# A two-block network in split float32: second projection in another block order, compressed layer with tokens stationary, and an end by tile

## What was changed

Five things. The front blocks run in the order 2, 3, 1, and block 0 ("front_a") and all gates blocks are cut into pieces put between the small products. The compressed layer holds the tokens (hi beside lo, 66 columns) stationary and streams hi and lo weights together as 256 columns; four small products with a stacked identity then add the parts and transpose. Index heads are issued two at a time into three PSUM banks, over the causal part of the keys only (128 and 256). ScalarE's sigmoid and tanh there become exponentials with a reciprocal on VectorE; four of eight selection rounds run ahead of the pair loop; the split of front unit 3 runs ahead of the norm's squares and inverse root. At the end, the last two units of `down2` go tile by tile, and the final norm, in fewer dependent steps, goes by tile and by half row on VectorE and ScalarE.

```diff
-... ("front", 8, 4, "act"), ("front_rest", 1, 1, "act"), ("cmp", 2, 0, ""), ("gates", 8, 4, "act"), ...
+... ("front", 6, 3, "act"), ("cmp_k", 1, 0, ""), ("front_rest", 1, 1, "act"), ("cmp_v", 1, 0, ""),
+    ("front_a", 2, 1, "act"), ("gates", 8, 4, "act"), ...
+FRONT_BLOCKS = (2, 3, 1)
+INDEX_BANK = (6, 4, 5)
 # VectorE
             final_rows("final1", x_sb, 1, s_fin)
+            split_lo(U0["front"] + 3)
             link(inverse_rms("mix2"))
 ...
-            for j in range(3, 8):
-                split_lo(U0["front"] + j)
-            split_lo(U0["front_rest"], n=8 * 192)
-            presplit("cmp")
+            split_lo(U0["front"] + 4)
+            split_lo(U0["front"] + 5)
+            split_lo(U0["cmp_k"])
 ...
-                link(V.tensor_tensor(t1, y, y, ALU.mult))
-                link(V.scalar_tensor_tensor(t1, t1, -0.5, var, ALU.mult, ALU.mult))
-                ins = V.scalar_tensor_tensor(y, t1, 1.5, y, ALU.add, ALU.mult)
+                link(V.tensor_tensor(e, g, y, ALU.mult))
+                ins = V.scalar_tensor_tensor(y, e, 1.5, y, ALU.add, ALU.mult)
 # TensorE
-                for j in range(16):
-                    for pn, (xp, wq) in enumerate(PASSES):
-                        ins = MM(bank(6, 30 * n, 30 * n + 30), wp[wq][:, P * j:P * j + P],
-                                 (x2h, x2l)[xp][:, 480 * n + 30 * j:480 * n + 30 * j + 30], ...)
+                for j in range(16):
+                    at = 966 * n + 60 * j
+                    ins = MM(ps[0:66, 7, 256 * n:256 * n + 256].rearrange("p (z n) -> p z n", z=2), m_hi[:, at:at + 66],
+                             both_halves(us)[:, :, P * j:P * j + P], start=j == 0, stop=j == 15)
+            def index_products(h):
+                if h:
+                    pe.wait_ge(s_rl, h - 1)
+                for T, (lo, hi) in enumerate(CAUSAL):
+                    for q in (h, h + 1):
+                        r = slice(32 * (q % 4), 32 * (q % 4) + 32)
+                        c0 = S * (8 + q // 4) + P * T
+                        ins = MM(bank(INDEX_BANK[q % 3], lo, hi), TT[r, c0:c0 + P], TT[r, 11 * S:11 * S + hi - lo],
+                                 start=True, stop=True)
 ...
+            cmp_products(0)
+            block_unit(U0["front_rest"], ..., before={4: index_inputs})
+            index_products(0)
+            cmp_products(1)
+            index_products(2)
+            front_a_piece(0)
+            index_products(4)
+            front_a_piece(1)
+            cmp_hidden()
+            index_products(6)
+            front_a_piece(2)
+            queries(5, C_QB)
+            front_a_piece(3)
+            queries(6, C_QB + 256)
+            front_a_piece(4)
+            cmp_kv()
+            front_a_piece(5)
+            keys(4, C_KS)
+            front_a_piece(6)
+            cmp_logits()
+            front_a_piece(7)
+            keys(7, C_KW)
+            gate_piece(0)
+            pe.wait_ge(s_clm, 1)
+            pair_logits(0)
 ...
+TOP_STEPS = {0: 1, 1: 1, 2: 1, 3: 1}
+TOPS_AHEAD = 4
+PIECES = {0: (1, 0), 1: (2, 1), 2: (2, 1), 3: (2, 0), 7: (2, 0), 11: (2, 0)}
 # end, VectorE
-            add_to_x("down2", 16, 0)
-            add_to_x("down2", 16, 1)
-            link(inverse_rms("final2"))
-            final_rows("final2", xn, 2, s_fin)
+            for T in range(2):
+                for nb in range(2):
+                    last_add(T, nb)
+                    last_gamma(T, nb)
+                last_rows(T)
 # end, TensorE
-                     between=lambda: up_flip(7, 0))
+                     between=lambda: up_flip(7, 0), by_tile=True)
```

More of the change, by code:

```diff
@@ L36 @@
         ("a_gu", 22, 11, "dve"), ("a_down", 11, 2, "dve"), ("kv", 6, 3, "act"), ("q", 4, 2, "act"),
[L37 to L38 removed]
+        ("b_out", 4, 2, "dve"), ("b_gu", 22, 11, "dve"), ("b_down", 11, 2, "dve"), ("front", 6, 3, "act"),
+        ("cmp_k", 1, 0, ""), ("front_rest", 1, 1, "act"), ("cmp_v", 1, 0, ""), ("front_a", 2, 1, "act"),
+        ("gates", 8, 4, "act"), ("branch_a", 2, 2, "dve"),
         ("branch_b", 2, 2, "dve"), ("out2", 4, 2, "dve"), ("up2", 16, 8, "act"), ("down2", 16, 2, "dve")]
@@ L219, in bank, with both @@
             return ps[:, b, lo:hi]
+        def both(t, cols, lo, n=512):
+            return t[:, 0:2 * cols].rearrange("p (t n) -> p t n", t=2)[:, :, lo:lo + n]
         def pair_banks(q, lo=0, hi=512):
@@ L330, in _ @@
             job_loop("b_gu", 2, 5)
-            for name in ("b_down", "front"):
-                job(name)
+            job("b_down")
+            for j in range(6):
+                row = 2 * FRONT_BLOCKS[j // 2] + j % 2
+                load(U0["front"] + j, 0, A["front"][row * P:row * P + P, :])
+            load(U0["cmp_k"], 0, A["cmp"][0:P, :])
             load(U0["front_rest"], 0, A["front_rest"], 8 * 192)
-            for name in ("cmp", "gates", "branch_a", "branch_b", "out2"):
+            load(U0["cmp_v"], 0, A["cmp"][P:2 * P, :])
+            for j in range(2):
+                load(U0["front_a"] + j, 0, A["front"][j * P:(j + 1) * P, :])
+            for name in ("gates", "branch_a", "branch_b", "out2"):
                 job(name)
@@ L662, in _ @@
             enter_norm("final1", "b_down", "mix2", [(GCOL["norm_mix_2"], a_hi)], "front")
+            split_hi(U0["front"] + 3)
             act.wait_ge(s_fin, 1)
@@ L665, in _, with front_block @@
             squares("mix2", x_sb, 1)
[L666 to L681, removed]
-            act.preload_act_table(ACT.Exp)
[L684 to L690, removed]
+            act.preload_act_table(ACT.Exp)
+            def front_block(job, b, done, col, n=512):
+                act.wait_ge(s_mm, done)
+                empty_group(G0[job] + b, both(front, W_FRONT, col, n), "front", hi=n)
             def index_relu(h):
@@ new lines, in _ @@
+            f0 = U0["front"]
+            front_block("front", 0, f0 + 2, 512 * FRONT_BLOCKS[0])
+            split_hi(f0 + 4)
+            split_hi(f0 + 5)
+            front_block("front", 1, f0 + 4, 512 * FRONT_BLOCKS[1])
+            split_hi(U0["cmp_k"])
+            act.wait_ge(s_peT, 1)
+            A_(peT, bank(4, 0, 32), ACT.Copy).then_inc(s_pec, 1)
+            split_hi(U0["front_rest"], n=8 * 192)
+            x2_hi(0)
+            x2_hi(1)
+            front_block("front", 2, f0 + 6, 512 * FRONT_BLOCKS[2])
@@ L703, in _ @@
             index_relu(3)
-            act.wait_ge(s_cmpp, 1)
[L705 to L708, removed]
+            act.wait_ge(s_gact, emptied(G0["front_rest"], "act"))
+            A_(gb.rearrange("p (t n) -> p t n", t=2), both(front, W_FRONT, C_GB, 24), ACT.Exp, scale=-1.0)\
+                .then_inc(s_gbe, 1)
+            index_relu(4)
+            index_relu(5)
@@ new lines, in _ @@
+            act.wait_ge(s_uarg, 1)
+            A_(gth, ga2, ACT.Exp, scale=-2.0).then_inc(s_tanh, 1)
+            split_hi(U0["gates"])
+            index_relu(6)
+            index_relu(7)
+            q_copy(12, ch(TT, 4, 2), 5, HD ** -0.5)
+            q_copy(13, ch(TT, 6, 2), 6, HD ** -0.5)
+            act.wait_ge(s_cmpp, 1)
+            A_(kcmpT, bank(7, 0, 30), ACT.Copy)
+            A_(vcmp, bank(7, 128, 256), ACT.Copy).then_inc(s_cmpc, 1)
+            split_hi(U0["gates"] + 1)
+            q_copy(14, ch(TT, 12, 2), 4, 1.0)
@@ L710, in gate_block @@
+            front_block("front_a", 0, U0["front_a"] + 2, 0)
+            q_copy(15, ch(TT, 14, 2), 7, 1.0)
+            split_hi(U0["gates"] + 2)
+            act.wait_ge(s_clm, 1)
+            A_(pc_v, pc_v, ACT.Exp).then_inc(s_cex, 1)
             def gate_block(b):
@@ L1113, in _, with x2_lo @@
                         ins = V.tensor_tensor(dst, src, pe_, ALU.add)
[L1114 to L1127, removed]
+                ins.then_inc(s_x2p, 1)
+            def x2_lo(n):
+                dve.wait_ge(s_x2h, n + 1)
+                V.tensor_tensor(x2(n, 1), x2_tokens(n), x2(n, 0).bitcast(fp32), ALU.subtract).then_inc(s_x2, 1)
+            dve.wait_ge(s_pec, 1)
+            x2_assemble(0)
+            x2_assemble(1)
+            x2_lo(0)
+            split_lo(U0["front_rest"], n=8 * 192)
+            x2_lo(1)
+            split_lo(U0["cmp_v"])
+            dve.wait_ge(s_gact, emptied(G0["front"] + 2, "act"))
+            V.tensor_scalar(wi.rearrange("p (t n) -> p t n", t=2), both(front, W_FRONT, C_WI, 8), (8 * 32) ** -0.5, None,
+                            ALU.mult).then_inc(s_wi, 1)
+            split_lo(U0["front_a"])
             def index_sum(h):
                 dve.wait_ge(s_rl, h + 1)
[L1132 to L1136, removed]
+                dve.wait_ge(*((s_ac, h) if h else (s_wi, 1)))
+                for T, (lo, hi) in enumerate(CAUSAL):
+                    r = pt[:, 512 * (h % 2) + lo:512 * (h % 2) + hi]
+                    s_ = sc[:, lo:hi]
                     w = wi[:, 8 * T + h:8 * T + h + 1]
@@ L1144, in _, with top_found, top_taken @@
             index_sum(1)
+            split_lo(U0["front_a"] + 1)
+            index_sum(2)
+            index_sum(3)
```

(172 more changed lines are left out.)

240 lines of the change are left out of this document (120 added, 120 removed).

## The computation

```python
def second_block(x, ...):
    h = rmsnorm_2(x, norm_mix)
    proj = h @ w_in                       # 1024 x 4288: queries, keys, values, index heads, gates
    q_a, k_a, v_a, q_i, k_i, w_i, q_b, kv_b, g_b, g_br = jnp.split(proj, split_pts, axis=-1)
    o_a = dsa_mixer(...)                  # index scores: sum over 8 heads of w_i * relu(q_i k_i),
                                          # causal, the top 64 keys of a row; softmax attention over these
    o_b = nsa_mixer(...)                  # compressed tokens, selected blocks and a window; gated by sigmoid(g_b)
    mix = sigmoid(gate_a) * (o_a @ w_branch_a) + sigmoid(gate_b) * (o_b @ w_branch_b)
    x = x + mix @ w_out
    h = rmsnorm_2(x, norm_mlp)
    x = x + jnp.square(jax.nn.relu(h @ w_mlp_in)) @ w_mlp_out
    return rmsnorm_2(x, norm_final)

def compress_blocks(kv, pe, w1, w2):      # once for keys, once for values: 15 blocks x 2 groups = 30 tokens
    blk = ...                             # blocks of 32 positions, stride 16, plus pe: 2048 values a token
    return jax.nn.gelu(blk @ w1) @ w2     # 2048 x 128, then 128 x 64
```

## Baseline

| | |
|---|---|
| measured time | 1043.09 us |
| profiled execution, its own time | 1038.9 us |
| its span on the core | 1036.9 us |
| TensorE busy (matmul) | 991.1 us, 96% of the span |
| TensorE weight load busy | 799.4 us |
| VectorE busy | 578.7 us |
| ScalarE busy | 493.9 us |
| mean granted TensorE clock | 0.977 |
| share of the chain that ended last | TensorE 90%, VectorE 5%, ScalarE 3% |

### Its profile

How to read it: one execution, slowest core, us unless ns; L and a number is a source line. 1 busy time by engine, 2 the same in 40 slices (tenths; PEclk the granted TensorE clock), 3 DMA queues, 4 the chain that set the end, 5 groups by cost and what they waited for, 6 DMA issues and landing times.

```text
span 1036.9 us, 12453 instructions
## 1 busy us (share of the span) xinstructions
PE 991.1 (96%) x4844; PEld 799.4 (77%) x4844; DVE 578.7 (56%) x847; ACT 493.9 (48%) x681; POOL 5.7 (1%) x13
## 2 busy tenths in 40 slices
PE   7999999999999989999999989899898999999995
PEld 5777888888878768888888868777566788888884
DVE  5554765555374454765654464435964766645433
ACT  6654543443364663644443354514667355534331
POOL 0000000000000000000000010000000000000000
PEclk9999999999999999999999999958999999999998
DMA  9615545455445304554546493322232455555541
GB/s 324 211 64 188 198 170 194 179 186 186 180 162 202 123 1 148 178 193 174 199 165 221 162 337 118 117 82 86 84 112 89 159 172 193 167 194 187 193 171 41
DMA packets 25925, 168.78 MB, mean 163 GB/s; under 512 B 2792, under 2 KB 3798, under 8 KB 6679
## 3 DMA queue, kind: packets, MB, share of 16 engines
q1 hardware_dynamic: 24647, 163.57, 44.8%
q0 software_dynamic: 1232, 4.57, 1.2%
HBM read 167.05 MB, written 1.08 MB: 162 GB/s over the span
## 4 chain that ended last, share of the span: by engine, by line
PE 90%; DVE 5%; ACT 3%; issue 1%; DMA 1%; SPq 0%; DVEq 0%; ACTq 0%
PE ps L1317 76%; PE ps L1761 2%; PE ps L1418 1%; PE ps L1600 1%; PE ps L1773 1%; DVE w_lo L805 1%; DMA raw<-in_in 1%; PE ps L1837 1%; PE ps L1919 1%; PE ps L1848 1%; PE ps L1663 1%; PE ps L1867 1%; ACT xn L390 1%; PE ps L1483 1%; PE ps L1492 1%
## 5 line engine op out<-in xcount | busy, mean ns | idle before, releaser
L805 DVE TENSOR_TENSOR w_lo<-raw,w_hi 128x2048 fp32r<-128x2048 f32 (+1 forms) x150 | 342.0, 2286 | 213.8 <-ACT w_hi L381 213.7
L381 ACT ACTIVATE w_hi<-raw 128x2048 fp32r<-128x2048 f32 (+1 forms) x150 | 286.1, 1915 | 191.5 <-DMA raw<-in_down 43.6
L1317 PE MATMUL ps<-w_hi,a_hi 128*128 128x512 f32 (+1 forms) x768 | 243.3, 398 | 9.3 <-DVE w_lo L805 6.7
L1317 PE MATMUL ps<-w_lo,a_hi 128*128 128x512 f32 (+1 forms) x768 | 237.1, 390 | 0.0
L1317 PE MATMUL ps<-w_hi,a_lo 128*128 128x512 f32 (+1 forms) x768 | 236.4, 389 | 0.0
L1317 PEld LDWEIGHTS ps<-w_hi,a_hi 128*128 128x128 f32 x768 | 140.0, 190 | 40.4 <-DVE w_lo L805 7.8
L1317 PEld LDWEIGHTS ps<-w_lo,a_hi 128*128 128x128 f32 x768 | 144.8, 189 | 30.5
L1317 PEld LDWEIGHTS ps<-w_hi,a_lo 128*128 128x128 f32 x768 | 144.6, 189 | 30.6
L1317 PE MATMUL ps<-w_hi,h_hi 128*128 128x512 f32 x304 | 96.2, 397 | 0.0
L1317 PE MATMUL ps<-w_lo,h_hi 128*128 128x512 f32 x304 | 95.5, 395 | 0.0
L1317 PE MATMUL ps<-w_hi,h_lo 128*128 128x512 f32 x304 | 95.4, 395 | 0.0
(11 more groups left out here) (234 smaller groups left out, 821.2 us busy)
## 6 DMA issues: line engine op xcount, KB each, us to landing
raw<-in_a_gu SPq DMA_DIRECT2D x22, 1024.0 KB, 4.8
raw<-in_b_gu SPq DMA_DIRECT2D x22, 1024.0 KB, 4.8
raw<-in_up SPq DMA_DIRECT2D x16, 1024.0 KB, 4.8
raw<-in_down SPq DMA_DIRECT2D x16, 1024.0 KB, 4.8
raw<-in_a_down SPq DMA_DIRECT2D x11, 1024.0 KB, 4.8
raw<-in_b_down SPq DMA_DIRECT2D x11, 1024.0 KB, 4.8
raw<-in_front SPq DMA_DIRECT2D x8, 1024.0 KB, 4.9
raw<-in_gates SPq DMA_DIRECT2D x8, 1024.0 KB, 4.8
```

Source lines behind the costliest of these rows:

```text
L381: A_(ring(w_hi, us)[:, 0:n], ring(raw, us)[:, 0:n], ACT.Copy).then_inc(s_hi, 1)
L805: V.tensor_tensor(ring(w_lo, us)[:, 0:n], ring(raw, us)[:, 0:n], ring(w_hi, us)[:, 0:n].bitcast(fp32), ALU.subtract).then_inc(s_lo, 1)
L1317: ins = MM(ps[:, b + T, 0:wd], chT(parts[ap_], c, T), wp[wp_][:, off:off + wd], start=(c == first and pn == 0), stop=(c == last and pn == 2))
```

## Timing with the edit

The edit saved 3.3% of the run time.

The changed kernel takes 1009.24 us (median of four runs, 1005.83 to 1011.07) where the kernel before takes 1042.92 us. The ratio is 0.9674 with a 95% interval of 0.9642 to 0.9705: faster by 33.7 us.

The account below looks back on a forecast made before the run. The kernel was taken as bound by TensorE nearly everywhere, with small serial work between front projection and pair loop. Terms 23 + 6 + 1 + 3 = 33 us off 1043.1 gave a forecast of 1010 us, range 1002 to 1021.

Parts of the forecast that it names:

- the small work: Between front projection and pair loop, 45.6 us: at most 29 us saved, less 6 us of new waits, net 23.
- New waits: In the shorter small-work stretch: 6 us set against the gain, as VectorE's splits, index sums, GELU and selection must fit.
- projection: Front stretch 610 to 630 us: moving the weight split ahead of an inverse root brings 6 us back.
- pair loop: Loop over head pairs: eight gate pieces moved in cost their 11 us there, but 6.2 us idle may absorb 1.
- end: After the last product, 10.8 us: work by tile should hide 3 to 4 us; 3 entered the sum.
- The form of the compressed products: Compressed layer: 32 products of 256 columns replace 96 of 30 columns, taking 18 us to an estimated 4.
- The pieces among them: Between the small products: front pieces cover waits, saving 3.6 us plus perhaps 1.5 of slow clock behind.
- the index products: Behind the compressed products: index products, in pairs with fewer keys, and logits return to full clock, 15.8 us becoming about 6.

## Review

### Why the prediction was right, and which of its terms were not

The forecast was 1010 us, and 1009.24 was measured; 33 us were to be gained, and the profiles show 33.4. Of these, 31.0 lie in one stretch, from the residual's last transposes at the start of the second projection to the first transposes of the mixed branches (211.8 us before, 180.8 after), and 2.4 behind the last product.

The main cause is the small work between the second projection (front) and the loop over twelve pairs of heads. Up to the first pair's logits the stretch takes 113.4 us before and 69.6 after. Of these 43.8 us, 5.7 come from a wait in the projection and its clock, and 9.5 are seven pieces of the gates blocks that now run inside the loop; the small work gives the other 28.6. New waits in the loop took 6.4 of it back, which leaves 22.2 where the forecast had 23. The other terms came out at 5.7 for 6 (projection), 3.1 for 1 (pair loop) and 2.4 for 3 (end). The mechanism held in the main term; that the sum met the measurement within half a microsecond is in part luck, as one low term made up for three high ones.

The small work's gain has two means. With all of the change but the wide compressed products the stretch is 18.2 us shorter than before, with these products alone 13.0.

- **The form of the compressed products.** The forecast took 18 us of 30-column products down to 4. They take 4.2 and four small products 1. With the old narrow products put back into the changed kernel the stretch grew by 12.8 us; with the wide ones alone put into the kernel before it shrank by 13.0 us (198.8 against 211.8). Narrow products follow one another no faster for their few columns: at full clock in the kernel before, products of 30 columns start 0.111 us apart and products of 192 columns 0.112, both on weights of 128 columns, and the wide ones, 256 columns on weights of 66, start about 0.12 apart. The Trainium skill says in "TensorE: Matmul & The Clock Gate", section "LDWEIGHTS (loading the stationary operand)", that a weight load takes time by its columns. The trace agrees only in part: from 640 to 700 us in the changed kernel the mean record of a load is 108 or 109 ns for 32 columns and 136 for 66, but for 128 columns it is 138 to 140 in the transposes and 185 to 194 in most other products. A third of the products is thus worth some 5.5 us at full clock (96 x 0.111 = 10.7, less 4.2 and 1.0). The rest of the 13 is clock: in the kernel before most of the narrow products started 0.213 us apart at the half level, and in both kernels what stood right behind them ran at that level too.
- **The pieces among them.** The forecast let pieces of one block of the second projection cover the waits between the small products. With the eight pieces put behind the small products the stretch grew by 8.4 us: 4.4 us of waits came back, and the granted clock was 0.50 to 0.54 from 655 to 665 us. With the wide form but the old order, the clock fell to 0.50 after a 2.4 us wait all the same, and half of the index heads, the logits and the start of the gates ran at that level. With the pieces but the narrow products, three of four pairs of index heads and the logits were at full clock. So only with both is the whole run of small products at full clock. Then the index products, the logits and the products for compressed keys and values take some 6 us instead of 15.8 with their waits, as forecast (3.7, 2.0 and 0.6). The pieces have a price: one takes some 1.58 us among small products and 1.38 in a row, 1.6 us for eight.
- **New waits.** Six us were set against the gain. One wait of 4.8 us came, for VectorE ahead of the second pair's logits, and 1.6 us of half clock behind it. The size was right. A weight split and two of the four selection rounds stand in it, as the forecast had it; the index sums and the GELU were done by 669 us, 13 us earlier. VectorE had stood idle 2.53 us for ScalarE's exponential of the compressed logits with this split and these rounds queued behind; another order there was not run.
- **The pair loop.** Here a term was missed: its 6.2 us of idle time was to absorb 1 us of the gate pieces moved into it (eight by the forecast, in fact seven, as one still runs ahead of the first pair's logits). Of the waits, 5.2 us are not there after the change (a weight split 1.9, transposed rows 0.9, 0.8 and 0.7, compressed probabilities 0.7, an emptied bank 0.2); the compressed probabilities' 0.7 lies just ahead of the first pair's logits, so 4.5 count for the loop. From these logits to the end of the stretch it went from 98.4 us with 24 pieces to 111.2 with 31. Seven pieces at 1.36 us are 9.5; of the other 3.3, the new wait with its clock is 6.4, less the 4.5, and 1.4 are three sets of transposes that moved into the loop.
- **The front.** The step that failed is that the earlier weight split brings back 6 us. With the split put back behind the norm's squares and inverse root the stretch grew by only 3.4 us, and TensorE's wait there was 2.9 us, with 2.7 us of half clock behind it, where it had been 4.3 us before and 0.9 was left after the change. The whole gain of the front is nearer to the forecast, about 5.7 us (54.2 us for four blocks and the rest; after the change three blocks, the rest and eight pieces, at the 1.36 us that such a piece takes in an uncut block, add up to 48.5). The difference goes with the inverse root in fewer steps, which the forecast counted for nothing: the chain to this split is 1.3 us shorter with it. The kernel with the split put back differs from the one before in more than the root, so this share is argued from the chain and was not run alone.
- **The end.** Three us were forecast and 2.4 measured: 10.8 became 8.4 us. The order by tile gives 1.8 of it (10.2 with it undone); the other 0.6 is put down to the shorter root.

What was not run alone: the pairing of the index heads, the shorter list of keys, the exponentials in place of sigmoid and tanh, the selection rounds ahead of the loop, and the shorter root. Beside the form's 13.0, the order's 8.4, the split's 3.4 and the end's 2.4, some 6 us of the gain lie with these, if the parts add up. The first two are a small share of TensorE's own time: at full clock two index heads in the old form took 1.14 us, in the kernel with the wide products alone, and a pair in the new form takes 0.92, some 0.9 us for eight heads. What waits they avoid is not known.

### What to carry to other kernels

Where a chain of small products stands between large ones, look at three things at once: a product with few moving columns may take as long as one with many (0.111 us here for 30 and 0.112 for 192), so hold the few tokens stationary and stream the weights; cut the next large product into pieces and put one at each place where a small product would wait; and look at the clock behind each wait that is left, as here waits of 2.4 to 4.8 us put some 3 to 16 us behind them at half speed (the longest with two more short waits in it), though one of 2.0 us in the kernel before left the clock at 1.00. Read a wait's price as the wait plus the half-clock rows behind it. Before crediting a moved instruction with a wait's end, see what else shortened the chain ahead of it.

### What the runs showed that was not expected

- TensorE's clock fell while the engine was busy without a gap. Among weight pieces, 48 products of 30 columns behind a stretch at 1.00 gave a granted clock of 0.68 over 10.7 us with PE busy 10.70 of them; 16 products of 256 columns in the same place stayed at 1.00. A row that shows TensorE busy all through does not say at which level it ran; the clock has to be read beside it.
- The first network lost clock by chance. At the end of the memory attention (380 to 400 us), with the same instructions in the same order, the granted clock was 1.00 in the profiled execution of the kernel before and 0.66 in that of the changed kernel, which cost 5.1 us there. A second profile of the changed kernel shows 0.91 in the same 20 us. Its four executions took 1005.83 to 1011.07 us with mean clocks of 0.989 to 0.995, the slower ones at the lower clock. A spread of half a per cent at one kernel fits that, so parts of a kernel are better compared by stretches.
